# A gated DeltaNet layer with its steps placed anew between half units of the weight products

**Profiler page.** The page is one execution under the profiler, slowest core; times in us unless marked ns, Lnnn a source line. Parts: engine busy times, 40 slices in busy tenths (PEclk is TensorE's granted clock), DMA queues, the critical chain, the costliest instruction groups (busy, mean ns, idle before and its releaser), DMA issues.

```text
span 1743.5 us, 22086 instructions
## 1 busy us (share of the span) xinstructions
PE 1612.7 (92%) x8095; PEld 1355.4 (78%) x8095; DVE 1248.3 (72%) x944; ACT 1007.6 (58%) x884; POOL 103.4 (6%) x125
## 2 busy tenths in 40 slices
PE   7987989899998987389999999999999999999995
PEld 7887978688886776268888888888888888888884
DVE  5865556545445434758888888898888888888986
ACT  4652454343433444247676677677766776776763
POOL 1467010000000000200000000000000000000000
PEclk9997999999999998589999999999999999999998
DMA  7562226365554442469999999999999999999991
GB/s 247 179 233 80 98 91 242 135 203 192 192 176 161 153 161 68 150 209 386 386 337 381 363 362 379 337 382 386 337 384 385 331 381 375 351 375 366 361 380 44
DMA packets 204630, 468.04 MB, mean 268 GB/s; under 512 B 11952, under 2 KB 18352, under 8 KB 204592
## 3 DMA queue, kind: packets, MB, share of 16 engines
q1 hardware_dynamic: 200080, 460.91, 73.1%
q10 hardware_dynamic: 3808, 4.51, 0.8%
q0 software_dynamic: 704, 2.10, 0.3%
HBM read 458.04 MB, written 9.45 MB: 268 GB/s over the span
## 4 chain that ended last, share of the span: by engine, by line
PE 85%; DVE 5%; POOL 4%; ACT 3%; issue 2%; DMA 1%; SPq 0%; POOLq 0%; ACTq 0%; DVEq 0%
PE ps L983 25%; PE ps L985 25%; PE ps L984 25%; PE ps L1336 2%; POOL X L501 1%; POOL ab L496 1%; PE ps L994 1%; PE ps L996 1%; PE ps L997 1%; ACT w_hi L560 1%; DVE w_lo L1557 1%; POOL raw L485 1%; POOL raw L473 1%; DMA raw<-in_gdn_w_in 1%; DMA by_slot<-X,sloti 0%
## 5 line engine op out<-in xcount | busy, mean ns | idle before, releaser
L1557 DVE TENSOR_TENSOR w_lo<-raw,w_hi 128x2048 fp32r<-128x2048 f32 x260 | 591.4, 2293 | 207.2 <-ACT w_hi L560 207.1
L560 ACT ACTIVATE w_hi<-raw 128x2048 fp32r<-128x2048 f32 x260 | 496.8, 1915 | 206.2 <-PE ps L985 181.9
L1557 DVE TENSOR_TENSOR w_lo_more<-raw,w_hi_more 128x2048 fp32r<-128x2048 f32 x168 | 375.8, 2285 | 18.7 <-ACT w_hi_more L560 17.8
L560 ACT ACTIVATE w_hi_more<-raw 128x2048 fp32r<-128x2048 f32 x168 | 315.4, 1906 | 0.0
L983 PE MATMUL ps<-w_hi,xeh 128*128 128x512 f32 x480 | 187.4, 390 | 1.5 <-ACT xeh L935 1.5
L985 PE MATMUL ps<-w_hi,xel 128*128 128x512 f32 x480 | 187.2, 390 | 0.0
L984 PE MATMUL ps<-w_lo,xeh 128*128 128x512 f32 x480 | 187.2, 390 | 0.0
L839 ACT ACTIVATE hTh<-ps 128x512 fp32r<-128x512 f32 (+1 forms) x63 | 40.7, 646 | 237.7 <-PE ps L1336 237.7
L983 PE MATMUL ps<-w_hi_more,xeh 128*128 128x512 f32 x416 | 166.5, 400 | 0.0
L985 PE MATMUL ps<-w_hi_more,xel 128*128 128x512 f32 x416 | 162.4, 390 | 0.0
L984 PE MATMUL ps<-w_lo_more,xeh 128*128 128x512 f32 x416 | 162.1, 390 | 0.0
(11 more groups left out here) (318 smaller groups left out, 2521.5 us busy)
## 6 DMA issues: line engine op xcount, KB each, us to landing
raw<-in_moe_w_gate SPq DMA_DIRECT2D x112, 1024.0 KB, 7.6
raw<-in_moe_w_up SPq DMA_DIRECT2D x112, 1024.0 KB, 7.9
raw<-in_moe_w_down SPq DMA_DIRECT2D x112, 1024.0 KB, 6.4
raw<-in_gdn_w_in SPq DMA_DIRECT2D x24, 1024.0 KB, 5.3
raw<-in_ffn_w_gate SPq DMA_DIRECT2D x14, 1024.0 KB, 5.1
raw<-in_ffn_w_up SPq DMA_DIRECT2D x14, 1024.0 KB, 5.1
raw<-in_ffn_w_down SPq DMA_DIRECT2D x14, 1024.0 KB, 4.8
raw<-in_sb_w_in SPq DMA_DIRECT2D x12, 1024.0 KB, 5.0
```

What stands on the lines that cost most here:

```text
L560: nc.scalar.activation(unit_hi(j), raw_slot(j), ACT.Copy).then_inc(hi_done, 1)
L1557: V.tensor_tensor(unit_lo(j), raw_slot(j), unit_hi(j).bitcast(F32), ALU.subtract).then_inc(lo_done, 1)
```

**Timings so far.**

- median of 3 runs: 1745.52 us (1744.51 to 1746.86)
- the profiled execution's own time: 1745.22 us
- its span in the profile: 1743.5 us
- TensorE (PE) busy: 1612.7 us, 92%
- VectorE (DVE) busy: 1248.3 us, 72%
- ScalarE (ACT) busy: 1007.6 us, 58%
- GpSimd (POOL) busy: 103.4 us, 6%
- mean granted clock of TensorE: 0.965
- the chain that ended last, by engine: PE 85%, DVE 5%, POOL 4%, ACT 3%, issue 2%, DMA 1%

**Reference program.**

```python
proj = x @ w_in                                   # 1024 -> q, k, v, z, b, a
qkv = causal_short_conv(qkv, conv_w)              # 4 taps, then silu
q, k = l2norm(q), l2norm(k)                       # each repeated for two heads of v
beta = sigmoid(b)
g = -exp(a_log) * softplus(a + dt_bias)           # decay rates
# per chunk of tokens and head
gcum = cumsum(g)
decay = where(tri, exp(gcum_i - gcum_j), 0)
L = where(strict, (k * beta) @ k.T * decay, 0)
T = inverse(I + L)                                # unit lower triangular
u, w = T @ (v * beta), T @ (k * beta * exp(gcum))
intra = where(tri, q @ k.T * decay, 0)
# scan over the chunks
v_new = u_i - w_i @ state
o = (q_i * exp(gcum_i)) @ state + intra_i @ v_new
state = state * exp(g_last) + k_dec.T @ v_new
# then
o = o * rsqrt(mean(o * o) + eps) * norm_w * silu(z)
out = o @ w_out
```

**Modification.**

- The decay rates g are computed ahead of the second half of k's squares and convolutions (ScalarE, VectorE), and TensorE's transposes of their input come one unit sooner.
- The chunks of columns are read in another order: the first z chunk stands ahead of the second q chunk.
- The packed blocks lie in `X[:, 1]` and no longer in the buffer of q's convolution. The packing stands before the attention weights and does not wait for `silu_done`.
- The passes of `lower`, the levels of the inverse and the steps of the scan stand between half units; a unit can be split in two parts (`part`). Before the levels TensorE now does units 15, 16, 17 and half of unit 18 (before: up to unit 16). All output projections stand behind the scan.
- The first unit is loaded and cast in quarters, and TensorE takes its high part as it comes (`stationary_first`).
- Two of the four copies of the level of 64 go from VectorE to ScalarE; the turned outputs use banks 2 and 3 in place of 2 and 6.

```diff
-CHUNKS = [("k", 0), ("k", 1), ("q", 0), ("q", 1), ("z", 0), ("z", 1), ("v", 0), ...
+CHUNKS = [("k", 0), ("k", 1), ("q", 0), ("z", 0), ("q", 1), ("z", 1), ("v", 0), ...
...
-        blocks = later[:, 0:SUB * SUB].rearrange("p (i j) -> p i j", j=SUB)
+        blocks = X[:, 1, :].rearrange("p (i j) -> p i j", j=SUB)
...
+            for k in range(4):
+                sp.dma_start(raw_slot(0)[:, k * 512:k * 512 + 512], gdn_w_in[0, k * P:k * P + P, CHUNK_COL["k"]:CHUNK_COL["k"] + 512])\
+                  .then_inc(first_in[k], 16)
...
 # ScalarE
-            hi(0)
+            for k in range(4):
+                act.wait_ge(first_in[k], 16)
...
             hi(3)
             first_tap(0)
             hi(4)
+            conv_silu(0)
             hi(5)
-            conv_silu(0)
-            first_tap(1)
-            hi(6)
-            for t in range(NT):
-                squares(kt_done, t + 1, 4 + t, ssqk, t, 0, ksq_done, t)
-            hi(7)
-            conv_silu(1)
             act.wait_ge(S_dve.sem, S_dve.after("ba"))
             nc.scalar.activation(onepeb[:], ba[:, :, 0:VH], ACT.Exp, scale=-1.0).then_inc(S_act.sem, 1)
...
             nc.scalar.activation(lsp[:], axdt[:], ACT.Ln, bias=1.0).then_inc(S_act.sem, 1)
-            hi(8)
-            first_tap(2)
+            first_tap(1)
+            for t in range(NT):
+                squares(kt_done, t + 1, 4 + t, ssqk, t, 0, ksq_done, t)
+            hi(6)
+            conv_silu(1)
+            hi(7)
             for t in range(NT):
                 squares(kt_done, NT + t + 1, 6 + t, ssqk, t, 4, ksq_done, NT + t)
+            first_tap(2)
+            decay(0)
...
 # TensorE
+            def stationary_first(bank, xh, xl):
+                def at(m):
+                    return ps[:, bank + m // 2, (m % 2) * SEQ:(m % 2 + 1) * SEQ]
+
+                for k in range(4):
+                    pe.wait_ge(first_hi, k + 1)
+                    for m in range(4):
+                        w = unit_hi(0)[:, k * 512 + m * P:k * 512 + m * P + P]
+                        nc.tensor.matmul(at(m), w, xh[:, k, :], start=k == 0 and m % 2 == 0, stop=False, skip_group_check=True)
+                        nc.tensor.matmul(at(m), w, xl[:, k, :], start=False, stop=False, skip_group_check=True)
+                pe.wait_ge(lo_done, units(0))
+                for m in range(4):
+                    for k in range(4):
+                        last = nc.tensor.matmul(at(m), unit_lo(0)[:, k * 512 + m * P:k * 512 + m * P + P], xh[:, k, :],
+                                                start=False, stop=False, skip_group_check=True)
+                last.then_inc(unit_used, 1)
...
-            unit(6)
             pe.wait_ge(S_dve.sem, S_dve.after("g"))
...
             lower(0)
-            unit(7)
+            unit(6, (1,))
             lower(1)
+            unit(7, (0,))
+            lower(2)
+            unit(7, (1,))
+            lower(3)
             unit(8)
-            lower(2)
             unit(9)
-            lower(3)
             unit(10)
             unit(11)
...
-            unit(14)
+            unit(15, (0,))
             v_to_tokens(0)
-            unit(15)
+            unit(15, (1,))
             unit(16)
+            unit(17)
+            v_to_tokens(1)
+            unit(18, (0,))
...
             w0(0)
-            unit(22)
+            w0(1)
+            v_to_tokens(3)
+            unit(20, (1,))
             state(0)
-            w0(1)
-            unit(23)
+            state(1)
             from_state(0)
-            state(1)
+            from_state(1)
+            unit(21, (0,))
             w1(0)
-            from_state(1)
+            w1(1)
+            w0(2)
             attend(0)
-            w0(2)
-            w1(1)
-            state(2)
             attend(1)
             w0(3)
+            unit(21, (1,))
+            state(2)
+            state(3)
             from_state(2)
-            state(3)
+            from_state(3)
+            unit(22, (0,))
             w1(2)
-            from_state(3)
-            attend(2)
+            w1(3)
+            unit(22, (1,))
+            unit(23, (0,))
             out_turned(0)
             out_turned(1)
-            w1(3)
-            project_out(0)
+            unit(23, (1,))
+            attend(2)
             attend(3)
...
 # VectorE
-            dve.wait_ge(silu_done, 4)
+            dve.wait_ge(xt_pe, 4)
             dve.wait_ge(lower_done, 2 * len(PASSES))
             for q in range(4):
                 b = slice(SUB * q, SUB * q + SUB)
                 V.transpose(out=blocks[b], in_=tt[b, :, b].rearrange("p h i -> p i h")).then_inc(packed, 1)
+                if q == 1:
+                    lo(10)
+            lo(11)
+            convolve(3)
+            lo(12)
+            attention(0)
+            attention(1)
             lo(13)
...
```

More of the change, by code:

```diff
@@ L233, in hybrid_trunk @@
         hi_done = sem("hi_done")
+        first_hi = sem("first_hi")
+        first_in = [sem(f"first_in{k}") for k in range(4)]
         lo_done = sem("lo_done")
@@ L322, in raw_count @@
         def raw_count(j, turn=0):
-            return 16 * (turn + (j - U_FFN) // RAW + 1) if j >= U_FFN else 16 * (j // GRAW + 1)
+            return 16 * (turn + (j - U_FFN) // RAW + 1) if j >= U_FFN else 16 * (j // GRAW + (j % GRAW > 0))
         block = ctx.enter_context(nc.Block())
@@ L336, in _ @@
                 sp.dma_start(X[:, t], x[0, t * P:(t + 1) * P, :]).then_inc(x_in[t], 16)
+            for k in range(4):
+                sp.dma_start(raw_slot(0)[:, k * 512:k * 512 + 512], gdn_w_in[0, k * P:k * P + P, CHUNK_COL["k"]:CHUNK_COL["k"] + 512])\
+                  .then_inc(first_in[k], 16)
             for c, (kind, i) in enumerate(CHUNKS):
                 for half in range(2):
-                    load(2 * c + half, 0, cols(gdn_w_in[0], half, CHUNK_COL[kind] + 512 * i), 4)
+                    if 2 * c + half:
+                        load(2 * c + half, 0, cols(gdn_w_in[0], half, CHUNK_COL[kind] + 512 * i), 4)
                 if c == 6:
@@ L539, in _ @@
             act.sem_inc(B_act.sem, B_act.lead)
+            act.sem_inc(hi_done, 1)
             for S in (dense, moe):
@@ L594, in first_tap @@
                 if n == 4:
+                    act.wait_ge(kq_done, 4)
+                elif n == 5:
                     act.wait_ge(qt_done, 4)
@@ L617, in gate @@
                 act.wait_ge(unit_used, units(2 * c + 1))
-                if i == 2:
-                    act.wait_ge(u64_done, 4)
+                if i > 1:
+                    act.wait_ge(t64_done, 4)
                 nc.scalar.activation(zs[i // 2][:, :, (i % 2) * 512:(i % 2) * 512 + 512],
@@ L673, in _ @@
             nc.scalar.activation(kdec[:], ps[:, 7, VH:2 * VH], ACT.Exp).then_inc(S_act.sem, 1)
+            hi(8)
+            decay(1)
+            decay(2)
             hi(9)
-            decay(0)
+            decay(3)
             hi(10)
+            conv_silu(2)
+            gate(0)
+            hi(11)
             first_tap(3)
[L678 to L682, removed]
+            nc.scalar.activation(rwh[:], rw[:], ACT.Copy).then_inc(R_act.sem, 1)
             act.wait_ge(den_done, 6)
             nc.scalar.activation(sk[:], ssqk[:], ACT.Sqrt, bias=RMS_EPS).then_inc(S_act.sem, 1)
-            conv_silu(2)
+            hi(12)
             conv_silu(3)
-            gate(0)
             hi(13)
+            gate(1)
             hi(14)
-            gate(1)
             hi(15)
-            for p, (t, half) in enumerate(PASSES):
-                squares(qt_done, p + 1, 4 + p, ssqq, t, 4 * half, qsq_done, p)
             first_tap(4)
@@ L698, in _ @@
             first_tap(5)
-            hi(18)
-            conv_silu(5)
+            for p, (t, half) in enumerate(PASSES):
+                squares(qt_done, p + 1, 4 + p, ssqq, t, 4 * half, qsq_done, p)
+                if p == 1:
+                    hi(18)
+                    conv_silu(5)
+            hi(19)
+            hi(20)
+            first_tap(6)
             bb = slice(SUB, 2 * SUB)
@@ L707, in _ @@
                                  scale=-1.0).then_inc(y32_done, 1)
-            hi(19)
+            conv_silu(6)
+            hi(21)
             act.wait_ge(u32_done, 1)
@@ L718, in _ @@
               .then_inc(t11_w, 1)
-            hi(21)
+            first_tap(7)
+            hi(22)
             def level64(src, dst, i, **kw):
@@ L724, in _ @@
             low, high = slice(0, 64), slice(64, P)
-            for i in (0, 2):
+            for i in range(4):
                 act.wait_ge(x64_done, i + 1)
                 level64(high, t11[high, 8 * i:8 * i + 8, :], i, scale=-1.0).then_inc(y64_done, 1)
-            first_tap(7)
-            hi(22)
+            conv_silu(7)
             for i in (0, 2):
@@ L775, in out_hi @@
                     act.wait_ge(unit_used, units(U_OUT + c - 4))
-                nc.scalar.activation(oTh[:, c % 4].rearrange("p a b -> p (a b)"), ps[:, (2, 6)[c % 2], :], ACT.Copy)\
```

(199 more changed lines are left out.)

39 lines of the change are left out of this document (11 added, 28 removed).

**Outcome.** Change in run time: -1.5%.

| | before | after |
|---|---|---|
| median | 1746.19 us (4 runs, 1744.51 to 1750.42) | 1720.58 us (4 runs, 1714.23 to 1723.38) |
| ratio | | 0.9845, 95% interval 0.9812 to 0.9877 |
| profiled execution, its span | 1745.22, 1743.5 us | 1723.38, 1721.6 us |
| TensorE busy, mean granted clock | 1612.7 us, 0.965 | 1612.8 us, 0.966 |
| ScalarE, VectorE, GpSimd busy | 1007.6, 1248.3, 103.4 us | 1015.1, 1247.6, 104.6 us |

A forecast was written before the change was run, and what follows sets the result against it. TensorE was taken to set the pace up to about 300 us, except where it waits for data. Savings of 17.5 + 6.7 + 4 = 28.2 us gave a forecast of 1717 us, range 1704 to 1735.

The forecast's parts named there:

- 17.5 us for these two waits: In the gated DeltaNet layer, TensorE's waits for the unpacked inverse (12.3 us) and first v heads (5.2 us) both vanish.
- 6.7 us from the clock: The granted clock, 0.67 over 20 us after the idle time, recovers without it: at most 6.7 us back.
- 4 us from the first unit: Loading in quarters lets high-part products begin before the whole unit's 1.92 us cast and 2.30 us subtraction end: about 4 us.
- TensorE has one and a half units more to do ahead of the inverse: Extra TensorE work before it needs the inverse, at six microseconds or so a unit, estimated at nine more.
- the wait for the first v heads: TensorE's 5.2 us wait goes, since two more units stand ahead of the first v transposes.
- The inverse comes sooner because the decay rates are computed sooner: Computing g before the squares starts GpSimd's products, at the head of the inverse's chain, some 10 us sooner.
- The scan comes out even: Small new waits and gains in the scan were taken as even.
- The way to slower: Half units, some 3 us, can't hide copies at four decay passes and eight scan handoffs: 36 us, 1753 us; slower 0.09.

**Why the prediction was right, and where its reasons were not.**

The forecast was 1717 us, from 1746 us to about 28 us less; measured were 1720.58 us, 25.6 us less. Direction and size held: the gain is 1.5%, with an interval of 1.2 to 1.9%. It is under 2%, and so is the forecast's own 1717 us; where less than 2% counts as the same, the chance of 0.87 for faster was too high. The main cause is the one named: TensorE's wait for the unpacked inverse fell from 12.3 to 1.1 us, and the wait of 5.2 us for the first v heads is gone too. TensorE's waits up to the mixer's end fell from 36.7 to 15.0 us, which is 21.7 of the 22.7 us by which the mixer ends sooner.

The forecast added up 17.5 us for these two waits, 6.7 us from the clock and 4 us from the first unit. In the two traces, before and after, the two waits gave 16.4 us and the first unit 3.1, and the span is 21.9 us shorter. TensorE's busy time up to the mixer's end is 267.4 and 266.5 us, so the clock gave back about 1 us at most. That the medians are 25.6 us apart, nearer to the sum, is in part luck: the four executions of the changed kernel took 1714.2 to 1723.4 us, and the traced one is the slowest of them.

1. *TensorE has one and a half units more to do ahead of the inverse, estimated at nine microseconds.* Right, and by the medians the largest part. With that work alone put behind the inverse again the kernel took 1733.4 us, by the ratios 0.67% of the time or 11.7 us more, and TensorE stood 12.2 us again. In that kernel's trace the mixer ended 6.0 us later, so the size is known only roughly. The forecast also let the wait for the first v heads go because two more units stand ahead of their transposes. That is a misreading: only half a unit more does (half of unit 15). In ScalarE's order the 16 squares of q stood ahead of the first v convolution and now stand behind it, so that this convolution begins at 114.61 in place of 123.62 us; no run tells the two apart.

2. *The inverse comes sooner because the decay rates are computed sooner.* The substitution did end 11.4 us sooner, but this reason failed. With the rates put back late the kernel took 1718.4 us, no more than with them early. The products with the rates then began at 54.3 in place of 43.4 us, and the substitution still began at 92.0 in place of 91.1 us. With early rates GpSimd had idled 8.2 us for the first `lower` pass, which TensorE begins at 56.85 and ScalarE at 58.98 us in their fixed orders; with late ones it worked from the products to the last mask with hardly a gap. (Before the change the products began at 59.7 us; what the remaining 5.4 us are worth no run shows.) The step that failed is counting the 10 us at the head of the chain as 10 us at its end. What moved the chain is where the four passes stand among TensorE's units, with ScalarE's and VectorE's orders to match: with the passes behind whole units, and the one and a half units behind the inverse in both kernels of the comparison, the substitution began at 99.0 in place of 89.6 us, the level of 32 at 154.5 in place of 145.1 us, and the medians were 1738.7 and 1733.4 us. So the passes' places are worth 5 to 6 us by the medians, with intervals that overlap a little, and 9 us of the chain.

3. *6.7 us come back from the clock.* This term failed. The forecast took the fall to 1.2 GHz for the work of the idle time. After the change TensorE has at most short waits ahead of the level of 32, and over its first 20 us the granted clock is 0.64 (0.67 before). With the 12.2 us of waiting put back it was 0.69 over the 20 us from 145 us. So in these traces the clock there does not follow the wait. With one in eight of the 32 by 32 products it stayed at 1.00 up to 156 us, where the changed kernel had 0.50 from 148 us, so the long rows of small products are a candidate. That is one execution, and other kernels with the full rows had 0.91 over the level, or 1.00 during a later row of 128: that the rows lower the clock is not settled. That removing the wait gave the clock back is refuted for the profiled run. The mean clock of whole executions did rise, from 0.957 to 0.965 (18 executions of the kernel before) to 0.966 to 0.973 (four of the changed one); how much of that is idle time that is gone, and where the rest lies, is open.

4. *About 4 us from the first unit in quarters.* The product that follows the first two units (with the weights of a and b) starts at 25.93 in place of 29.04 us: 3.1 us. The wait is not gone but moved: in place of 7.6 us TensorE now waits 1.3, 0.9 and 2.4 us, the last for the low part of the second unit. Behind that wait some 12 products start 0.21 us apart in place of 0.12 (the granted clock is 0.79 from 16 to 24 us), as some 18 did behind the longer wait before.

5. *The scan comes out even.* Its waits fell from 4.8 to 3.2 us, a small gain.

6. *The way to slower, half units too short to hide the copies, 36 us.* Not seen: the longest wait at a half unit or a handoff of the scan is 1.8 us, and all of TensorE's waits up to the mixer's end are 15.0 us.

Why the chain gave 11.4 us and not the 15.5 us by which the substitution began sooner: the substitution takes 53.3 us in place of 49.2. More low parts of weights are now computed by VectorE beside it, eight in place of six, and a GpSimd step that meets one lasts 2.4 to 2.9 us in place of well under 1 us. With those low parts cut to 128 columns the substitution took 37.5 us. That was hardly worth anything any more: the kernel took 1717.0 us, because TensorE reached the inverse no sooner than 142.9 us. Chain and TensorE are now nearly balanced; the prediction had no such term.

With the passes and the one and a half units both put back, the kernel took 1738.7 us, a ratio of 0.9946 to the kernel before. So some 9 us, a third of the gain, belong to the rest: the first unit, the first v heads and the scan by the traces; these were not taken apart.

**What to carry to other kernels.**

Before an earlier start at the head of a chain is priced, look for the next idle time on that chain: it is worth only what it moves at the end, and an engine that takes its steps in a fixed order can hold the chain at its own place. A consumer that stands at the end of a long chain gains twice, from a sooner chain and from independent work put ahead of the wait, and the second ends when the wait does. A clock that is low behind a wait need not be low because of it; price its return only where the same work is seen at the high clock.

**What the runs showed of the hardware.**

- GpSimd steps that read on-chip memory stand while VectorE subtracts two operands in that memory: at 98.11 and 103.19 us they last 2.48 and 2.52 us, each beginning within 0.5 us of a 2.3 to 2.5 us subtraction, and the same steps without one take well under 1 us. Cutting nine such subtractions, eight of them beside this work, to a sixteenth shortened 53.3 us of GpSimd work to 37.5 us. The Trainium skill, page "SBUF — State Buffer", section "Who interferes with whom", states that a VectorE instruction with two SBUF inputs contends with a GpSimd instruction that reads SBUF (SBUF is that on-chip memory). The same page of the Trainium skill, section "Summary: rules for kernel authors", adds that the second one to issue fully blocks until the first finishes. The traces agree: the excess of about 2 us is what was left of the subtraction. VectorE's products with one operand in PSUM (0.69 us each) lengthened no step to that extent.
- A row of 128 products of 32 by 32 took 6.01 us in the changed kernel with the clock falling to 0.50, 6.85 us behind the long wait before the change at 0.50, and 4.13 us in the kernel with the passes behind whole units, where the clock was 1.00 during it. One program differs between its executions too: the four of the changed kernel had mean granted clocks of 0.966, 0.967, 0.968 and 0.973 and took 1723.4, 1721.4, 1719.7 and 1714.2 us. The 0.007 between the first and the last are, as an estimate, some 12 us of 1720, so the clock alone can account for the 9 us between them.
